# Keys of an encoder layer transposed by transfers of SyncE instead of by TensorE, and the last output tile in three parts

**Trace summary.** The page is one execution under the profiler, slowest core; times in us unless marked ns, Lnnn a source line. Parts: engine busy times, 40 slices in busy tenths (PEclk is TensorE's granted clock), DMA queues, the critical chain, the costliest instruction groups (busy, mean ns, idle before and its releaser), DMA issues.

```text
span 948.1 us, 16529 instructions; the slowest of 8 cores (943.0 to 948.1 us)
## 1 busy us (share of the span) xinstructions
PE 921.7 (97%) x5686; PEld 447.8 (47%) x5686; DVE 399.3 (42%) x622; ACT 332.3 (35%) x561; POOL 214.0 (23%) x290
## 2 busy tenths in 40 slices
PE   4799999999999999999999999999999999999998
PEld 2366654455554444444444444444444444444443
DVE  3466658676655656787734211122111111122211
ACT  3366556378887885122332210011101110011100
POOL 4233038833322423754412300000000000000000
PEclk9899999999999999999999999999999999999999
DMA  8977664388747863999786962200021000310012
GB/s 197 232 167 135 100 134 86 79 149 188 164 103 144 198 154 89 198 230 312 219 178 130 185 101 89 89 0 1 1 111 67 1 1 23 111 45 0 1 46 88
DMA packets 62978, 107.78 MB, mean 114 GB/s; under 512 B 21937, under 2 KB 37809, under 8 KB 62514
## 3 DMA queue, kind: packets, MB, share of 16 engines
q0 software_dynamic: 12384, 36.84, 24.3%
q1 hardware_dynamic: 50514, 69.89, 24.3%
HBM read 107.84 MB, written 27.83 MB: 143 GB/s over the span
## 4 chain that ended last, share of the span: by engine, by line
PE 90%; DMA 5%; issue 1%; DVE 1%; ACT 1%; POOL 1%; SPq 0%; DVEq 0%; ACTq 0%; POOLq 0%
PE ps L574 32%; PE ps L681 16%; PE ps L341 14%; PE ps L464 9%; PE ps L544 6%; DMA xt<-xe 3%; PE ps L520 3%; PE ps L528 3%; DMA gts<-sg 2%; PE ps L440 2%; PE ps L416 2%; PE ps L481 1%; PE ps L497 1%; PE ps L556 1%; PE ps L332 1%
## 5 line engine op out<-in xcount | busy, mean ns | idle before, releaser
L574 PE MATMUL ps<-hT,WGU 128*128 128x512 bf16 x1408 | 306.0, 379 | 0.0
L574 PEld LDWEIGHTS ps<-hT,WGU 128*128 128x128 bf16 x1408 | 137.6, 98 | 165.2
L1038 ACT ACTIVATE sgb<-ps 128x512 f32<-128x512 f32 x88 | 52.5, 597 | 359.9 <-PE ps L574 359.9
L831 DVE TENSOR_TENSOR uT<-ps,sgb 128x512 bf16<-128x512 f32 x88 | 60.9, 692 | 247.7 <-ACT sgb L1038 247.7
L681 PE MATMUL ps<-WD,uT 128*128 128x512 bf16 x704 | 152.6, 379 | 0.0
L464 PE MATMUL ps<-hT,wgr 128*128 128x512 bf16 x512 | 124.6, 380 | 1.6 <-ACT th L987 0.9
L681 PEld LDWEIGHTS ps<-WD,uT 128*128 128x128 bf16 x704 | 68.8, 98 | 83.1
L907 DVE TENSOR_TENSOR x2t<-ps,x2t 128x1024 f32<-128x1024 f32 x16 | 19.6, 1224 | 132.1 <-PE ps L681 132.1
L464 PEld LDWEIGHTS ps<-hT,wgr 128*128 128x128 bf16 x512 | 44.2, 98 | 56.6 <-issue 14.1
L1156 POOL TENSOR_SCALAR sg<-th 128x512 bf16<-128x512 f32 x64 | 41.7, 657 | 125.0 <-ACT th L987 65.5
L544 PE MATMUL ps<-Wout,yT 128*128 128x512 bf16 x256 | 60.3, 379 | 0.0
(11 more groups left out here) (107 smaller groups left out, 946.3 us busy)
## 6 DMA issues: line engine op xcount, KB each, us to landing
xt<-xe SPq DMA_DIRECT2D x29, 512.0 KB, 7.9
WGU<-w_gu POOLq DMA_DIRECT2D x22, 512.0 KB, 8.3
gts<-sg SPq DMA_DIRECT2D x64, 128.0 KB, 3.9
gl<-gts SPq DMA_DIRECT2D x32, 256.0 KB, 8.1
out<-xt SPq DMA_DIRECT2D x16, 512.0 KB, 8.2
x2t<-out SPq DMA_DIRECT2D x16, 512.0 KB, 3.3
out<-x2t SPq DMA_DIRECT2D x16, 512.0 KB, 2.6
WD<-w_dn POOLq DMA_DIRECT2D x22, 256.0 KB, 21.0
```

What stands on the lines that cost most here:

```text
L574: ins = PE.matmul(bank(2 * s + half), lhsT=WGU[j][:, half, c, :], rhs=hT[:, c, u * 512:(u + 1) * 512], start=(c == 0), stop=(c == 7))
L831: DVE.tensor_tensor(out=uT[j][:], in0=bank(2 * s + 1), in1=sgb[s][:], op=ALU.mult).then_inc(s_u, 1)
L1038: ACT.activation(out=sgb[s][:], in_=bank(2 * s), func=AF.Silu).then_inc(s_silu, 1)
```

**Starting point.**

| | before |
|---|---|
| time, median of 3 runs | 951.64 us (950.72 to 951.65) |
| the profiled execution: its own time | 949.14 us |
| its span, slowest core | 948.1 us (all cores 943.0 to 948.1) |
| PE busy | 921.7 us, 97% |
| DVE, ACT, POOL busy | 399.3, 332.3, 214.0 us |
| granted TensorE clock, mean | 0.995 |
| PE in the chain that ended last | 90% |
| DMA, mean share of 16 engines, 50 to 75 us | 0.82 |

**Task.**

```python
h = rms_norm(x, norm_mix)
q_a, k_a, v_a, q_b, k_b, v_b, g_a, g_b = jnp.split(h @ w_in, IN_SPLITS, axis=-1)
q_a = rms_norm(q_a.reshape(B, T, 8, 64), q_norm_a);  k_a = rms_norm(k_a.reshape(B, T, 8, 64), k_norm_a)
q_b = rms_norm(q_b.reshape(B, T, 8, 64), q_norm_b);  k_b = rms_norm(k_b.reshape(B, T, 2, 64), k_norm_b)
o_a = neighbourhood_attention(q_a, k_a, v_a, rpb_a)
o_b = sliding_window_attention(q_b, k_b, v_b, sink_b, t5_table)
y = sigmoid(g_a) * (o_a @ w_branch_a) + sigmoid(g_b) * (o_b @ w_branch_b)
x = x + y @ w_out
h = rms_norm(x, norm_ffn)
x = x + (silu(h @ w_gate) * (h @ w_up)) @ w_down
```

**Modification.** Each key tile, once normalised, is transposed by one transfer of SyncE from `qn` into `kst`, a ring of three tiles in SBUF. GpSimd multiplies tiles 0 to 16 by the norm weights on their way to `KAT` and `KBT`; ScalarE does tiles 17 to 19, during the query projections. VectorE waits for the transfer of tile m - 3 before it writes `qn` again; a transfer waits until the tile three before it is out of `kst`. The last output tile is done as 512, 256 and 256 columns, each with its own sum and store.

```diff
-    qn = [at("qn%d" % i, [128, 1024], BF16, ZS + 8320 + 2048 * i) for i in range(3)]
+    qn = [at("qn%d" % i, [128, 640], BF16, ZS + 8320 + 1280 * i) for i in range(3)]
+    kst = [at("kst%d" % i, [128, 5, 128], BF16, ZS + 12160 + 1280 * i) for i in range(3)]
...
+    KPOOL = 17
...
+    LAST = [(6, 0, 512), (7, 512, 256), (4, 768, 256)]
...
-        def turn(m):
-            pT = bankbf(5)
-            PE.wait_ge(s_qn, m + 1)
-            if m > 0:
-                PE.wait_ge(s_turn, m)
-            for c in range(width(m) // 128):
-                ins = PE.transpose(out=pT[:, c * 128:(c + 1) * 128], in_=qn[m % 3][:, c * 128:(c + 1) * 128],
-                                   identity=ident[:])
-            ins.then_inc(s_ttr, 1)
...
                 PE.wait_ge(s_qn, 34)
+                PE.wait_ge(s_keys, KPOOL)
+                PE.wait_ge(s_keyl, NE - KPOOL)
...
-            if e >= 2:
-                turn(e - 2)
             k_group(e)
 
         for tt in range(NT):
             q_group(tt)
-            if tt < 2:
-                turn(NE - 2 + tt)
...
+                if tile == NT - 1:
+                    for piece, (bk, c0, w) in enumerate(LAST):
+                        if piece == 2:
+                            PE.wait_ge(s_fin, tile)
+                        for j in range(NFC):
+                            ins = PE.matmul(bank(bk)[:, 0:w], lhsT=uT[j][:, i * 128:(i + 1) * 128],
+                                            rhs=WD[j][:, c0:c0 + w], start=(j == 0), stop=(j == NFC - 1))
+                        ins.then_inc(s_dmm, 1)
+                    continue
...
             if 3 <= m < NE:
-                DVE.wait_ge(s_ttr, m - 2)
+                DVE.wait_ge(s_kT[m % 3], 16 * (m // 3))
...
+                if tile == NT - 1:
+                    DVE.wait_ge(s_x2l[tile % 2], 16 * (tile // 2 + 1))
+                    for piece, (bk, c0, w) in enumerate(LAST):
+                        DVE.wait_ge(s_dmm, tile + 1 + piece)
+                        v = x2t[tile % 2][:, c0:c0 + w]
+                        DVE.tensor_tensor(out=v, in0=bank(bk)[:, 0:w], in1=v, op=ALU.add).then_inc(s_fin, 1)
+                    continue
...
         for tt in range(NT):
             square(NE + tt)
-            if tt < 2:
-                turned(NE - 2 + tt)
+            if 1 <= tt <= NE - KPOOL:
+                key_scale(KPOOL + tt - 1)
...
+        def key_scale(m):
+            POOL.wait_ge(s_kT[m % 3], 16 * (m // 3 + 1))
+            if m == 0:
+                POOL.wait_ge(s_scale, 3)
+            ins = POOL.tensor_scalar(out=KAv[:, :, m // 2, :, m % 2, :],
+                                     in0=kst[m % 3][:, 0:4, :].rearrange("p a (b c) -> p a b c", c=16),
+                                     scalar1=qsA[:, 0:1], scalar2=None, op0=ALU.mult)
+            if width(m) == 640:
+                ins = POOL.tensor_scalar(out=KBT[:, (m - 1) * 128:m * 128], in0=kst[m % 3][:, 4, :],
+                                         scalar1=qsB[:, 0:1], scalar2=None, op0=ALU.mult)
+            ins.then_inc(s_keys, 1)
...
+            if e >= NE - KPOOL:
+                key_scale(e - (NE - KPOOL))
...
+        def k_transpose(m):
+            SP.wait_ge(s_qn, m + 1)
+            if 3 <= m < KPOOL + 3:
+                SP.wait_ge(s_keys, m - 2)
+            SP.dma_start(out=kst[m % 3][:, 0:width(m) // 128], in_=qn[m % 3][:, 0:width(m)],
+                         transpose=True).then_inc(s_kT[m % 3], 16)
...
+            if e >= 1:
+                k_transpose(e - 1)
+        k_transpose(NE - 1)
...
+        for piece, (_, c0, w) in enumerate(LAST):
+            SP.wait_ge(s_fin, NT + piece)
+            SP.dma_start(out=out[(NT - 1) * 128:, c0:c0 + w], in_=x2t[1][:, c0:c0 + w]).then_inc(s_ost[1], 16)
```

More of the change, by code:

```diff
@@ L236, in build_program @@
     s_rcpk, s_rstdk, s_rstdq = sem("rcpk"), sem("rstdk"), sem("rstdq")
-    s_qn, s_ttr, s_turn = sem("qn"), sem("ttr"), sem("turn")
+    s_qn, s_keys, s_keyl = sem("qn"), sem("keys"), sem("keyl")
+    s_kT = [sem("kT%d" % i) for i in range(3)]
     s_tab, s_zero = sem("tab"), sem("zero")
@@ L388, in q_group @@
                 PE.wait_ge(s_qn, 20)
-                PE.wait_ge(s_turn, 20)
             else:
@@ L950, in root @@
             ACT.activation(out=rstd[s][:, 0:nh], in_=ssq[s][:, 0:nh], func=AF.Sqrt).then_inc(s_rstdk, 1)
[L952 to L956, removed]
+        def key_scale(m):
+            ACT.wait_ge(s_kT[m % 3], 16 * (m // 3 + 1))
             ins = ACT.activation(out=KAv[:, :, m // 2, :, m % 2, :],
-                                 in_=pT[:, 0:512].rearrange("p (a b c) -> p a b c", b=8, c=16),
+                                 in_=kst[m % 3][:, 0:4, :].rearrange("p a (b c) -> p a b c", c=16),
                                  func=AF.Copy, scale=qsA[:, 0:1])
             if width(m) == 640:
-                ins = ACT.activation(out=KBT[:, (m - 1) * 128:m * 128], in_=pT[:, 512:640],
+                ins = ACT.activation(out=KBT[:, (m - 1) * 128:m * 128], in_=kst[m % 3][:, 4, :],
                                      func=AF.Copy, scale=qsB[:, 0:1])
-            ins.then_inc(s_turn, 1)
+            ins.then_inc(s_keyl, 1)
         def exp_A(n):
@@ L1047, in act_program @@
                 v_copy(FRONT[e])
-            if e >= 2:
-                turned(e - 2)
             square(e)
@@ L1240, in pool_program @@
                 POOL.wait_ge(s_qn, 36)
-                POOL.wait_ge(s_turn, NE)
+                POOL.wait_ge(s_keyl, NE - KPOOL)
             if n >= 8 and n % 4 == 0 and n < 40:
@@ L1400, in sp_program @@
         x2t_load(1)
-        for tile in range(NT):
+        for tile in range(NT - 1):
             SP.wait_ge(s_fin, tile + 1)
@@ L1405, in sp_program @@
                 x2t_load(tile + 2)
+        for piece, (_, c0, w) in enumerate(LAST):
+            SP.wait_ge(s_fin, NT + piece)
+            SP.dma_start(out=out[(NT - 1) * 128:, c0:c0 + w], in_=x2t[1][:, c0:c0 + w]).then_inc(s_ost[1], 16)
         SP.wait_ge(s_ost[0], 128)
-        SP.wait_ge(s_ost[1], 128)
+        SP.wait_ge(s_ost[1], 16 * (7 + len(LAST)))
     PT_DONE = [max(j for j in range(32) if pv_unit(j) // 10 == n // 10 and pv_unit(j) - 3 <= n <= pv_unit(j)) + 1
```

**Effect.** The edit cost 1.0% of the run time.

| | before | after |
|---|---|---|
| time, median | 951.18 us | 961.47 us |
| ratio to before | | 1.0102, 95% interval 1.0055 to 1.015 |
| profiled span, slowest core | 948.1 us | 957.3 us (cores 947.1 to 957.3) |
| last matmul's end to the end of the span | 4.2 us | 2.5 us |

One disturbed run of 1072.81 us lifts the median after; the other three took 958.38, 958.79 and 964.16 us, and the ratio goes by runs like those. The kernel became slower, by about 10 us, where 7 us less was forecast.

A forecast was written before the change was run, and what follows sets the result against it. The prediction took the matrix engine to bound the projection stage. From 951.6 us it took 5.9 for the transposes, 0.8 for the last sum and 0.4 for the store: 944.5 us; it predicted 944.6 us, range 942.5 to 948.5 us.

The forecast's parts named there:

- What leaves TensorE's queue shortens the step.: Projection stage: matrix engine bounds, so work leaving its queue shortens each step; 98 key transposes out, 5.9 us over 20 tiles.
- The transfers land in 2.4 us; the ring lets a tile take 14 us.: Key transfers: landing 2.4 us after issue (128 KB query tile); ring of three allows nearly three steps, some 14 us.
- The way to slower.: Projection stage: transposes' small packets share queues with loads; key tiles take 15.4 us, step 5.8 us, end 957 us; chance 0.06.
- GpSimd does about 1 us more in a step.: Projection stage: GpSimd does about 1 us more in a step of 4.8 us, behind the row statistics, not ahead.
- The end of the kernel, -1.2 us.: Last output tile: last sum falls from 1.23 to about 0.4 us, smaller store perhaps 0.4 us less; terms 0.8 and 0.4.

**Why the prediction was wrong.**

The main cause of the slowdown: a key transfer issued together with the loads of the two bias tables (2.7 MB, sent off by GpSimd within 1.2 us) took 17.8 to 20.8 us on the eight cores, where the ring of three tiles bridges 9.0 to 9.6 us from the issue of a transfer. VectorE then could not write the ring, TensorE waited 7.9 to 14.1 us in all for normalised keys, and restarted at a granted clock of 0.50. With the same loads spread over nine steps the kernel took 945.3 us instead of some 960 us (ratio to before 0.9973 instead of 1.0102); with the key transfers left out, 943.7 us (0.9942).

- **"What leaves TensorE's queue shortens the step."** Held: the step went from 5.05 to 4.77 us, and with the transfers out the kernel gained 5.8 us, some 1.8 of them by the last tile. The size was too high. The stage from the key product of tile 2 to the first score product went from 138.7 us (76.9 + 61.8) to 134.4 us (73.3 + 61.1) without transfers, 4.3 us, where 5.9 us were taken for the transposes. Of those 5.9 us, 0.2 lie ahead of the stage and 0.4 are small waits in the chain's pieces; and TensorE then waited 0.9 us for normalised keys, where it had waited for none.
- **"The transfers land in 2.4 us; the ring lets a tile take 14 us."** This step failed, in both its numbers. The 2.4 us came from transfers in the query stage, not from the stretch where the new ones go. The median key transfer took 5.0 to 7.6 us on the cores, and one on every core met the table loads and took 17.8 to 20.8 us. Those loads' own time to landing stood in the trace of before, longer than the ring, and was the one to compare (DMA issues, 95 to 130 us: size, us to landing):

```profile
tabAsb<-tabA POOLq DMA_DIRECT2D x1, 1920.0 KB, 17.4
tabBsb<-tabB POOLq DMA_DIRECT2D x1, 768.0 KB, 21.2
```

  The 14 us are three steps of 4.8 us; on core 7 a transfer of 20.2 us made VectorE wait 11.2 us, so it had 9.0 us. In that stretch only every second step has a value product, and three steps took 10.7 us; 1.6 us of them had gone before the issue. A median time to landing says nothing for a ring, which breaks at the longest.
- **The way to slower.** The prediction's strongest rival, that small packets of the transposes share the queues with the loads, named the mechanism, though the queues are different ones and what is shared is the 16 DMA engines. It charged every tile the 15.4 us of a weight load and gave all of it 6 in 100; its own terms, ten steps of 5.8 instead of 4.8 us on top of 944.5 us, give about 955 us and not 957. The mechanism needs only one slow transfer, so that the time came near the rival's 957 us is in part luck. On core 7 the key stage took 84.1 us against 73.2 us with the transfers left out: TensorE's wait is 8.8 us longer (9.7 against 0.9 us), and the other 2.1 us fit the stretch of some 4 us at half clock after it. The loads of query weights did harm too, on three cores: transfers of 10.4 to 14.5 us, which on core 1 cost TensorE 5.6 us.
- **"GpSimd does about 1 us more in a step."** It did 2.2 us more (1.56 and 0.60 us). This did not make the step longer: with the scaling in place and the transfers out the step held, and with the scaling cut to 16 columns TensorE still waited 9.3 us or more and the time did not fall (it was 967.9 us). But it isn't free: from 84 to 130 us on core 7 SyncE waited eight times, 8.8 us in all, for GpSimd to empty `kst` before it issued a transfer, which takes from what the ring bridges.
- **The end of the kernel, -1.2 us.** Right in kind, somewhat low: the last tile in three parts, alone, gained 1.8 us. The sum took 0.42 us instead of 1.23 us. The last tile's 66 matmuls, 44 of them of 256 columns, took 9.56 us where two tiles of 44 matmuls had taken 19.01 us, so half the columns cost half the time.

Why a transfer of 160 KB waits out loads on another queue can be argued from the packets. The changed kernel has 76,450 - 62,978 = 13,472 packets more, 13,216 of them under 512 bytes, so about 660 a key tile, or 41 on each of the 16 DMA engines. The table loads came as 319 packets of some 8.8 KB, 20 on each engine. The Trainium skill, "DMA: Bandwidth & Descriptors", section "Queues, rings and completion order", says that an engine takes turns between the queues that have work, a packet at a time. By that rule a key transfer has to let all 20 large packets pass before its 41 small ones are through, so it lands when the tables do; the trace of core 7 agrees, with the tables landing 16.0 and 19.3 us after their issue at 105 us and the key transfer after 20.2 us. This takes a packet of the profile for a packet of that rule. That the packet size is the reason is argued, not shown: no run changed it, and a queue that is served in another order could look the same.

Rings of five tiles instead of three showed a second cost. The key transfers still took up to 21 us and TensorE's wait for keys fell to between 0.9 and 2.0 us, yet the kernel took 949.9 us. GpSimd had waited 15.4 to 16.9 us for the slow transfer and then had five key tiles to scale in a row, to 129.6 us on core 0; the last value store waited for GpSimd, and the first query root for that store. TensorE waited 3.4 to 3.9 us for queries, and the query stage took 64.6 to 67.6 us instead of 61.1 us. So a deeper ring moves the wait to whoever reads the ring and has other work behind it.

Open: on four cores of the changed kernel the output projection up to the first SwiGLU product took 85.7 to 86.5 us instead of 83.6 to 84.1 us, with the store `out<-xt` at 14.6 to 16.6 us in the chain. One core of the kernel with only the last tile changed shows 86.0 us too, with the same store at 15.1 us, so it isn't particular to the key change; whether late cores meet it more often wasn't tried.

**What to carry to other kernels.**

Before moving work from a compute engine to a transfer in a loop, list what every queue carries beside it, and compare the longest time to landing in that stretch, not the median elsewhere, with the time the ring bridges. Count that time from the issue of a transfer and in the shortest steps of the stretch: here it was 9 us and not 14. If a large load sits in the stretch, cut it and spread it first: here that was worth 1.3%. Look also at what else the engine that reads the ring has to do: held up by one transfer, it does all of that late.

**What the runs showed of the hardware.**

- The time to landing of the same key transfer, 160 KB, went from 2.6 us to 20.2 us on one core, and up to 24.3 us on a core of the kernel with the scaling cut.
- Issuing a transposing transfer took SyncE 1.2 us at the least, and one took 13.4 us behind the table loads (core 7 after the change); a plain load or store took mostly 0.35 to 0.6 us.
- GpSimd took 1.56 us for 512 columns written in runs of 16, and 0.60 us for 128 columns. The Trainium skill, "GPSIMD Engine Reference", section "3.1 Elementwise — side-by-side cycle accounting", gives 769 ns, measured, for 512 elements in its best case; the time here is twice that, and decides.
- On core 7 TensorE stood still from about 117 to 126 us; the granted clock was 0.99 from 115 to 120 us, 0.50 (1.2 GHz) from 120 to 130 us, and 0.98 in the 5 us after.
